# Interleaving the two halves of neighbouring attention heads, and two spectral buffers, in a hybrid backbone step

## The edit

The scores of head h+1 are put ahead of the V product, the sum and the normalisation of head h, in both attentions. In the grid attention the load of the bias table of head h+1 goes just ahead of those scores; the table keeps its two buffers and `rd` is as it was. In the short Hyena convolution `ys` gets a second buffer, taken in turn by group.

```diff
--- before.py
+++ after.py
@@ -497,10 +497,10 @@
                     stx(XD, XDR, t, XT[ti], XTR[ti])
         endph(ph)
 
-    def attn_head(qT_ap, kT_fn, nkt, nq, v_fn, bias_fn, ET, ETR, OT_ap, OTR, REC, RECR, rd):
+    def attn_head(qT_ap, kT_fn, nkt, nq, v_fn, bias_fn, ET, ETR, OT_ap, OTR, REC, RECR, rd, part="sp"):
         per = 512 // nq
         kt = 0
-        while kt < nkt:
+        while kt < nkt and "s" in part:
             g = min(per, nkt - kt)
             bk = nb()
             for i in range(g):
@@ -515,6 +515,8 @@
             P.add("act", lambda e, kt=kt, g=g, bk=bk: e.activation(
                 out=ET[:, kt * nq:(kt + g) * nq], in_=PB[bk][:, 0:g * nq], func=AF.Exp), reads=[PBR[bk]], writes=[ETR])
             kt += g
+        if "p" not in part:
+            return
         bk = nb()
         for i in range(nkt):
             P.add("pe", lambda e, i=i, bk=bk: e.matmul(PB[bk][0:64, 0:nq], lhsT=v_fn(i), rhs=ET[:, i * nq:(i + 1) * nq],
@@ -584,13 +586,18 @@
         RECs = [P.psb(pb_, "rec%d" % i, [64, 512], F32) for i in range(2)]; RECRs = [Res() for _ in range(2)]
         XT2 = [P.psb(pb_, "bxt%d" % i, [128, D], F32) for i in range(2)]; XT2R = [Res() for _ in range(2)]
         for s in range(4):
-            for h in range(NH):
+            def head_args(h, s=s):
                 p0 = (h % 2) * 64
                 qT_ap = QKT[p0:p0 + 64, h // 2, s * 256:(s + 1) * 256]
                 kT_fn = lambda kt, p0=p0, h=h, s=s: QKT[p0:p0 + 64, 8 + h // 2, s * 256 + kt * 128:s * 256 + (kt + 1) * 128]
                 v_fn = lambda kt, h=h, s=s: VB[:, s * 2 + kt, h * 64:(h + 1) * 64]
-                attn_head(qT_ap, kT_fn, 2, 256, v_fn, lambda kt: None, ETs[h % 2], ETRs[h % 2],
-                          OT[:, h, :], OTR, RECs[h % 2], RECRs[h % 2], [QKTR, VBR])
+                return (qT_ap, kT_fn, 2, 256, v_fn, lambda kt: None, ETs[h % 2], ETRs[h % 2],
+                        OT[:, h, :], OTR, RECs[h % 2], RECRs[h % 2], [QKTR, VBR])
+            attn_head(*head_args(0), part="s")
+            for h in range(NH):
+                if h + 1 < NH:
+                    attn_head(*head_args(h + 1), part="s")
+                attn_head(*head_args(h), part="p")
             for tt in range(2):
                 t = s * 2 + tt
                 ldx(XD, XDR, t, XT2[tt], XT2R[tt])
@@ -678,22 +685,30 @@
             P.add("sp", lambda e: e.dma_start(
                 out=VBh[:, 8:10, :], in_=VD[2048:2304, :].rearrange("(t p) n -> p t n", p=128)),
                 reads=[VDR], writes=[VBhR], dma=True)
-            for h in range(NH):
+            act_t = [t_ for t_ in range(8) if any(
+                min(max(8 * j + qr - 4, 0), 24) <= hs + 2 * t_ + a_ < min(max(8 * j + qr - 4, 0), 24) + 8
+                for qr in range(8) for a_ in range(2))] + [8, 9]
+
+            def head_args(h, j=j, act_t=act_t):
+                bt, btR = BT[h % 2], BTR[h % 2]
+                p0 = (h % 2) * 64
+                qT_ap = QT[p0:p0 + 64, h // 2, :]
+                kT_fn2 = lambda i, p0=p0, h=h: KTh[p0:p0 + 64, h // 2, act_t[i] * 128:(act_t[i] + 1) * 128]
+                v_fn2 = lambda i, h=h: VBh[:, act_t[i], h * 64:(h + 1) * 64]
+                bias_fn2 = lambda i, bt=bt: (bt[:, act_t[i], :] if act_t[i] < 8 else None)
+                return (qT_ap, kT_fn2, len(act_t), 512, v_fn2, bias_fn2, ETs[h % 2], ETRs[h % 2],
+                        OT[:, h, :], OTR, RECs[h % 2], RECRs[h % 2], [QTR, KThR, VBhR, btR])
+
+            def load_bt(h, j=j):
                 bt, btR = BT[h % 2], BTR[h % 2]
                 P.add("pool", lambda e, bt=bt, h=h, j=j: e.dma_start(out=bt[:], in_=btab[h, j]), writes=[btR], dma=True)
-                p0 = (h % 2) * 64
-                qT_ap = QT[p0:p0 + 64, h // 2, :]
-                kT_fn = lambda kt, p0=p0, h=h: KTh[p0:p0 + 64, h // 2, kt * 128:(kt + 1) * 128]
-                v_fn = lambda kt, h=h: VBh[:, kt, h * 64:(h + 1) * 64]
-                bias_fn = lambda kt, bt=bt: (bt[:, kt, :] if kt < 8 else None)
-                act_t = [t_ for t_ in range(8) if any(
-                    min(max(8 * j + qr - 4, 0), 24) <= hs + 2 * t_ + a_ < min(max(8 * j + qr - 4, 0), 24) + 8
-                    for qr in range(8) for a_ in range(2))] + [8, 9]
-                kT_fn2 = lambda i, kT_fn=kT_fn, act_t=act_t: kT_fn(act_t[i])
-                v_fn2 = lambda i, v_fn=v_fn, act_t=act_t: v_fn(act_t[i])
-                bias_fn2 = lambda i, bias_fn=bias_fn, act_t=act_t: bias_fn(act_t[i])
-                attn_head(qT_ap, kT_fn2, len(act_t), 512, v_fn2, bias_fn2, ETs[h % 2], ETRs[h % 2],
-                          OT[:, h, :], OTR, RECs[h % 2], RECRs[h % 2], [QTR, KThR, VBhR, btR])
+            load_bt(0)
+            attn_head(*head_args(0), part="s")
+            for h in range(NH):
+                if h + 1 < NH:
+                    load_bt(h + 1)
+                    attn_head(*head_args(h + 1), part="s")
+                attn_head(*head_args(h), part="p")
             for ti in range(4):
                 t = j * 4 + ti
                 ldx(XD, XDR, t, XT2[ti % 2], XT2R[ti % 2])
@@ -870,7 +885,10 @@
         proj_fm(pi_, "hin", hT, hTR, ntok, hy_w_in, 0, 24, ev_u)
         endph(pi_)
         pc_ = P.phase()
-        YS = P.psb(pc_, "ys", [128, 2 * nfc, 512], BF16); YSR = Res()
+        nys = 2 if L <= 256 else 1
+        YSs = [P.psb(pc_, "ys%d" % i, [128, 2 * nfc, 512], BF16) for i in range(nys)]
+        YSRs = [Res() for _ in range(nys)]
+        gcnt = [0]
         small = (L <= 256)
         nfb = nfc if small else 2
         pcd = {"FB": [P.psb(pc_, "dfb%d" % i, [128, ntc, 2, 128], BF16) for i in range(nfb)],
@@ -900,7 +918,10 @@
         for o in range(2):
             for s_ in range(nseq):
                 for hh in range(2):
-                    def consY(i, br, bi, o=o, hh=hh):
+                    YS, YSR = YSs[gcnt[0] % nys], YSRs[gcnt[0] % nys]
+                    gcnt[0] += 1
+
+                    def consY(i, br, bi, o=o, hh=hh, YS=YS, YSR=YSR):
                         if small:
                             kre = KS[:, o, i, hh * 512:(hh + 1) * 512]
                             kim = KS[:, o, nfc + i, hh * 512:(hh + 1) * 512]
...
```

More of the change, by code:

```diff
@@ L941, in hyena @@
                                     fc = gh * nfc + f_
-                                    P.add("pe", lambda e, fc=fc, f_=f_, gh=gh, cc=cc, bk=ibk[cc]: e.matmul(
+                                    P.add("pe", lambda e, fc=fc, f_=f_, gh=gh, cc=cc, bk=ibk[cc], YS=YS: e.matmul(
                                         PB[bk][:, 0:TB], lhsT=YS[:, fc, cc * 128:(cc + 1) * 128], rhs=GB[gh][:, f_, :],
```

## The program it belongs to

```python
# context attention: per prompt, 256 queries x 256 keys, 16 heads of 64
s = einsum('bqhd,bkhd->bhqk', q * 64**-0.5, k)
o = einsum('bhqk,bkhd->bqhd', softmax(s), v)

# latent attention: a 32 x 64 grid of queries; each sees 8 rows x 16 columns
# of keys, with a learned bias, and all 256 cached context keys, in one softmax
s_lat = where(mask, einsum(q_b, k_blk) + bias, -inf)
p = softmax(concatenate([s_lat, s_ctx]))
o = einsum(p_lat, v_blk) + einsum(p_ctx, v_ctx)

# Hyena, twice: y = irfft(rfft(z, 2L) * rfft(filter, 2L))[:L] + z * bias
#   L = 256 for four prompts a core, L = 2048 for the grid
```

## Baseline

| | before |
|---|---|
| time, two runs | 9599.44 and 9867.67 us, median 9733.55 |
| the profiled execution: its time, span of its slowest core | 9651.45 us, 9649.9 us |
| TensorE matmul busy | 7051.2 us, 73% of the span |
| VectorE, ScalarE, GpSimd busy | 32%, 14%, 11% |
| context heads, first to last | about 657 to 933 us |
| short Hyena convolution (inverse DFT) | 2137 to 2528 us |
| grid heads, first to last | 3809 to 5177 us |
| TensorE idle there until the last `ys` of a group was written (L926) | 155.0 us, 16 times |

### Profiler output for the unedited kernel

One profiled execution on the slowest core, in us unless ns is written; L12 is line 12 of the kernel. 1 busy time (PEld: TensorE's weight loads), 2 busy tenths in 40 slices (PEclk: granted clock), 3 DMA queues, 4 the chain that ended last, 5 costly groups with the idle time before them and its releaser, 6 DMA issues.

```text
span 9649.9 us, 99721 instructions; the slowest of 8 cores (9512.6 to 9649.9 us)
## 1 busy us (share of the span) xinstructions
PE 7051.2 (73%) x28613; PEld 2991.1 (31%) x28613; DVE 3103.5 (32%) x3888; ACT 1361.1 (14%) x2210; POOL 1078.7 (11%) x1088
## 2 busy tenths in 40 slices
PE   5876678443387876777876997868894788887489
PEld 2332233121133432222222443423332333333244
DVE  1326242333423440322233332451203412211643
ACT  0021111111011112232322111100002200000011
POOL 1000100114200000000000000011300022211000
PEclk8765689676688987666666998968796899998799
DMA  8450756341266435343344536415463455555543
GB/s 126 77 103 27 124 94 96 103 107 57 83 105 109 75 89 123 61 96 87 57 96 93 94 53 110 81 58 175 164 195 98 132 191 180 198 174 173 140 81 57
DMA packets 724313, 1047.79 MB, mean 109 GB/s; under 512 B 142296, under 2 KB 531865, under 8 KB 684697
## 3 DMA queue, kind: packets, MB, share of 16 engines
q0 software_dynamic: 504672, 345.02, 25.3%
q1 hardware_dynamic: 143004, 517.44, 16.3%
q10 hardware_dynamic: 76096, 178.96, 4.8%
HBM read 1181.65 MB, written 192.04 MB: 142 GB/s over the span
## 4 chain that ended last, share of the span: by engine, by line
PE 52%; DMA 25%; DVE 12%; issue 5%; ACT 3%; POOL 2%; DVEq 0%; SPq 0%; ACTq 0%; POOLq 0%
PE pb L468 18%; PE pb L487 10%; DMA kd<-ko 6%; PE pb L942 4%; DMA wi<-ffn_w_in 3%; PE pb L538 3%; PE pb L520 3%; PE pb L719 3%; DMA dfb<-fwd 3%; PE pb L410 3%; DVE rec L529 2%; ACT et L515 2%; PE pb L525 2%; DVE xb L394 2%; PE pb L383 2%
## 5 line engine op out<-in xcount | busy, mean ns | idle before, releaser
L468 PE MATMUL pb<-xmt,wi 128*128 128x512 bf16 x8448 | 1939.8, 394 | 165.6 <-DMA wi<-ffn_w_in 149.7
L468 PEld LDWEIGHTS pb<-xmt,wi 128*128 128x128 bf16 x8448 | 843.4, 101 | 1242.5 <-issue 438.8
L475 DVE TENSOR_TENSOR at<-sg,pb 128x512 bf16<-128x512 f32 x528 | 363.0, 688 | 1780.4 <-PE pb L468 1744.1
L487 PE MATMUL pb<-wo,at 128*128 128x512 bf16 x4224 | 931.0, 384 | 0.0
L942 PE MATMUL pb<-gb,ys 128*128 128x512 bf16 (+1 forms) x2560 | 587.2, 398 | 243.4 <-POOL ys L926 167.0
L719 PE MATMUL pb<-vt,dfb 128*128 128x512 bf16 x2368 | 559.5, 396 | 127.6 <-DMA dfb<-fwd 83.3
L383 PE MATMUL pb<-ident_bf,xb 128*128 128x128 bf16 x1296 | 163.0, 306 | 665.0 <-DVE xb L394 665.0
L529 DVE RECIPROCAL rec<-pb 64x256 f32<-64x256 f32 (+1 forms) x128 | 326.3, 2549 | 914.0 <-PE pb L525 913.5
L487 PEld LDWEIGHTS pb<-wo,at 128*128 128x128 bf16 x4224 | 417.2, 99 | 511.6 <-issue 57.1
L719 PE MATMUL pb<-hs,ffb 128*128 128x512 bf16 x2224 | 507.2, 389 | 88.1 <-DMA ffb<-fwd 30.1
L473 ACT ACTIVATE sg<-pb 128x512 f32<-128x512 f32 x528 | 315.3, 597 | 1767.2 <-PE pb L468 1767.1
(11 more groups left out here) (141 smaller groups left out, 6142.4 us busy)
## 6 DMA issues: line engine op xcount, KB each, us to landing
wi<-ffn_w_in POOLq DMA_DIRECT2D x264, 512.0 KB, 5.8
ffb<-fwd SPq DMA_DIRECT2D x68, 1024.0 KB
dfb<-fwd SPq DMA_DIRECT2D x68, 1024.0 KB
gb<-inv SPq DMA_DIRECT2D x32, 2176.0 KB
bt<-btab POOLq DMA_DIRECT2D x64, 1024.0 KB, 8.1
wo<-ffn_w_out POOLq DMA_DIRECT2D x16, 2816.0 KB, 29.1
kd<-ko ACTq DMA_DIRECT2D x160, 256.0 KB
wm<-mod_w POOLq DMA_DIRECT2D x72, 512.0 KB, 7.3
```

Of the source, the lines that this page charges most:

```text
L468: P.add("pe", lambda e, wb=wb, gu=gu, kc=kc, bk=bk, sbk=sbk, jj=jj: e.matmul(PB[bk][:], lhsT=wb[:, kc, gu, jj * 128:(jj + 1) * 128], rhs=X ...
L475: P.add("dve", lambda e, sg=sg, bu=bu, j=j, sbk=sbk: e.tensor_tensor(out=AT[:, j, sbk * 512:(sbk + 1) * 512], in0=sg[:], in1=PB[bu][:], op ...
L487: P.add("pe", lambda e, j=j, ti=ti, n=n, bk=bk: e.matmul(PB[bk][:], lhsT=AT[:, j, ti * 128:(ti + 1) * 128], rhs=WO[:, j, n * 512:(n + 1) * ...
```

## Forecast, written ahead of the run

Grid attention was to be bound by late bias-table loads followed by slow scores and V products. 9650 + 280 - 20 - 15 gave about 9895 us; predicted 9900 us, range 9770 to 10010.

## Measured

The edit cost 3.5% of the run time.

| | before | after |
|---|---|---|
| time, median (runs) | 9815.69 us (10) | 10124.3 us (11) |
| extent of the runs | 9574.91 to 10172.96 | 9896.13 to 10499.16 |
| after / before | | 1.0353, 95% interval 1.0233 to 1.0473 |
| profiled execution: time, span of core 0 | 9651.45, 9649.9 us | 10015.21, 9861.6 us |

The change makes the kernel slower: the interval runs from 2.3 to 4.7%. In some executions of either kernel the cores of one die (four of the eight), or of both, run at a lower granted clock and take longer, which lifts both medians, and the ratio leaves those executions out.

The account below looks back on a forecast made before the run.

Parts of the forecast that it names:

- The main cause: Grid attention: the load for head h+2 waits for head h's V product; 8.6 us to landing, the sum covering 2 to 4.
- The period of a head: Grid attention: 8.6 us plus scores plus V product; 22.6 us for ten tiles against 17.1, 19.6 for eight against 13.4.
- The allowance in the sum: Grid attention: some work may run at the higher clock, so +5 us for each of 56 exposed heads, 280 us.
- heads without exposure: Grid attention: the eight heads not exposed to the table wait give back some 20 us.
- VectorE's wait of 0.24 us a head: Context heads: bound by VectorE, which waits only 0.24 us a head; 64 of those are 15 us saved.
- The second spectral buffer: Short Hyena convolution: brings nothing, since a group's products need its forward DFT, which follows the previous inverse on TensorE.
- the level: Whole kernel: the starting time of 9650 us to which the forecast gains and losses were added.
- The strongest way to no loss: Grid attention: unbroken matmuls lift the clock to full, ten-tile period near 16.6 us, time about 9650; within 2% given 0.23.

## Review

### Why the prediction was wrong in the time and right in the mechanism

**The main cause, as predicted.** The kernel got slower because TensorE now waits for the bias table of nearly every grid head. The forecast was that each bias-table load, released only when the V product of head h ends, would now stand right ahead of the scores of head h+2. It is the cause: TensorE's waits for the table in the grid attention went from 12.6 to 396.5 us on core 0 and the stage from 1435.1 to 1727.1 us; with the interleaving kept, and the V products alone no longer marked as readers of the table, the waits were 17.1 us and the stage 1347.5 us. The same edit in the old order moved the stage only to 1422.8 us, and with the old order of the grid alone put back it took 1429.6 us. The list of readers was longer than the truth all along; the old order hid it, because a whole head lay between the release and the use (18.65 us from the issue of a load to the scores that need it, where a load takes about 8).

**The period of a head, as predicted.** 22.6 us were forecast for ten key tiles and 19.6 us for eight, from the load, the scores and the V product one after another. Measured on core 0 were 21.5 to 23.1 and 18.8 to 20.3 us, past the first few heads of a block. Its terms held too: from the end of the V product (4236.68) to the first score matmul (4245.62) 8.9 us passed, where 8.6 were forecast, and the scores took 9.6 us at the lower clock.

**The allowance in the sum was somewhat too kind.** The periods in the forecast are 5.5 and 6.2 us above those of before, but 5 us a head were carried into the sum, for a part at the higher clock, and 20 us were given back for heads without exposure: 260 us, where the full 5.5 and 6.2 us, for 28 heads each, would have given 308 us. Measured were 292 us on core 0 and 296 us on core 4 (its granted clock over the whole execution 0.803 before, 0.781 after), so this term was some 32 us too small. The scores ran at the lower clock: a score matmul took 604 ns on average and its bias matmul 607 ns, where 497 and 480 ns were measured before. The allowance for a part at the higher clock was hardly met: only some V products were faster than the forecast's 4.4 us (3.19 us for ten V matmuls in one head, 4.40 us in the head before it), and on average a V matmul took 578 ns for 594 ns before.

The Trainium skill has the pattern in "TensorE: Matmul & The Clock Gate", section "HAM oscillation — how this bites in real kernels": where each iteration ends in a DMA wait, the array falls back to the low clock at each wait and pays a slow start again. The trace agrees: the scores behind each wait ran at the lower level, and the same 2953 matmuls were busy for 1162.16 us instead of 1054.55 us, at a granted clock of 0.64 for 0.68. The fall itself was not new: in the old order, too, the clock fell in nearly every head, behind a wait of 1.83 us for VectorE and not for a DMA.

**The gains.** For the context heads 15 us were forecast, by VectorE's wait of 0.24 us a head; measured were 20.9 us, since the period went from 2.51 to 2.18 us. VectorE's waits for the sum account for 13.3 us of it (27.8 to 14.5 us), so the forecast had its term right; where the rest came from was not looked into. The second spectral buffer was said to bring nothing. TensorE's waits for `ys` were 155.0 us in 16 places before and 150.3 us in 16 places after, and the stage went from 420.4 to 424.6 us. By the order of the code the products that fill the second buffer need the forward transform of their own group, which stands behind the previous inverse transform in TensorE's list, so the first buffer is free by then. The trace before bears this out: GpSimd, which writes `ys`, waited for VectorE's products (66.4 us), and no wait for TensorE's reading of `ys` is listed.

**The step that failed: the level.** The sum was laid on 9650 us, the time of one profiled execution, and the range, 130 us down and 110 us up from 9900 us, took in what the change might do and left out how far executions of one kernel lie apart. Ten runs of the kernel before had a median of 9815.69 us and reached 10172.96 us; the two that were known at the time, 9599.44 and 9867.67 us, already lay 268 us apart, which is more than the forecast effect. The kernel after has a median of 10124.3 us, above the range of 9770 to 10010 us and 229 us above the sum of 9895 us. Of these 229 us, 166 lie in the level (9815.69 instead of 9650 us) and 64 in the difference of the medians, 308.6 us where 245 us were forecast.

The effect itself came out near the forecast. The ratio of 1.0353 would be 341 us on 9650, where 245 us (1.025) were forecast, inside the interval of 1.0233 to 1.0473. On dies with a granted clock above 0.79 the kernel took 9856 us after, and before 9636 and 9561 us in the profiled execution and 9609 us when it was measured with the experiments: 220, 295 and 247 us more. About 270 us are found in the stages of core 0 (+292 and -21 us). Whether the change costs anything beyond them is not shown; the interval is too wide for that.

**The other side.** The strongest way to no loss was a clock lifted to full by an unbroken run of matmuls. It did not come: the run is broken by the wait itself, and even where the wait was taken away the granted clock of the stage was 0.67 on core 0 and 0.69 on core 4, against 0.68 on both before. What that kernel gained, it gained from the closed gaps: TensorE's waits for the exponentials (85.1 us) were gone and those for a PSUM bank fell from 110.4 to 99.0 us, where the stage got 87.6 us shorter.

### What to carry to other kernels

When an order of work is interleaved, ask of every rotated buffer who its last reader is in the new order, and how much of the in-order engine's list stands between that reader and the next use: two buffers gave a head of lead (17 us and more) in the old order and 2.3 us in the new one, with the same lists of readers. Mark as readers only what reads; a reader too many costs nothing until an order makes it the last one. And a second buffer buys nothing where the work that would fill it early is itself behind the reader of the first in one engine's list.

### What the runs showed of the hardware that had not been expected

TensorE stayed at its lower clock through a run of matmuls without a gap: in the changed kernel, after an idle time of 6.79 us, the 18 score matmuls of a ten-tile head followed one another from 4245.62 to 4255.20 us at about 0.54 us each (one starts 0.32 us after another at the higher level, 0.54 at the lower), at a granted clock of 0.50, and the clock rose only during the V product behind them (0.83 from 4255.2 to 4260.4 us). Closing gaps did not raise the granted clock either: with the table's wait removed the grid attention of core 0 ran at 0.67, in the old order at 0.68, and in most heads about half of the scores still ran 0.54 us apart behind a wait of 1.83 us for a PSUM bank. In the kernel before, matmuls were at the lower level within 1.4 us of the end of that wait in 57 of the 60 heads of core 0 that had it.
